# Output and cross-output projections as plain fp32 products, and another plan of weight buffers

**Profiler page.** The page is one execution under the profiler, slowest core; times in us unless marked ns, Lnnn a source line. Parts: engine busy times, 40 slices in busy tenths (PEclk is TensorE's granted clock), DMA queues, the critical chain, the costliest instruction groups (busy, mean ns, idle before and its releaser), DMA issues.

```text
span 354.8 us, 6370 instructions; the slowest of 8 cores (351.1 to 354.8 us)
## 1 busy us (share of the span) xinstructions
PE 329.5 (93%) x2726; PEld 303.9 (86%) x2726; DVE 211.7 (60%) x299; ACT 158.0 (45%) x230; POOL 32.2 (9%) x36
## 2 busy tenths in 40 slices
PE   7796999999998999999988899978799999999991
PEld 5686998899897897899988789978799999999990
DVE  1346387774195892279999996698999920000004
ACT  1455057473207543255487545779589720000001
POOL 0000000000920001000060000240000000111200
PEclk9699899999999986999999999999899999999998
DMA  6999449994307764340794658399999999992001
GB/s 100 335 334 329 179 116 310 290 344 172 118 17 200 274 229 157 120 125 11 261 307 163 259 197 257 126 292 324 342 345 339 347 336 345 346 314 103 2 2 61
DMA packets 13788, 78.30 MB, mean 221 GB/s; under 512 B 1784, under 2 KB 2304, under 8 KB 5824
## 3 DMA queue, kind: packets, MB, share of 16 engines
q1 hardware_dynamic: 13312, 77.21, 65.6%
q0 software_dynamic: 304, 0.66, 0.5%
q10 hardware_dynamic: 144, 0.03, 0.1%
HBM read 76.69 MB, written 1.33 MB: 220 GB/s over the span
## 4 chain that ended last, share of the span: by engine, by line
PE 73%; DVE 17%; ACT 3%; issue 3%; DMA 3%; POOL 1%; SPq 0%; DVEq 0%
PE ps L1142 16%; PE ps L741 14%; PE ps L751 7%; DVE wlo L1156 6%; PE ps L818 6%; PE ps L810 6%; PE ps L927 3%; DMA krg<-w_in 3%; PE ps L928 3%; PE ps L932 2%; DVE a_hl L1416 2%; PE ps L775 2%; PE ps L801 1%; PE ps L1060 1%; PE ps L1083 1%
## 5 line engine op out<-in xcount | busy, mean ns | idle before, releaser
L1156 DVE TENSOR_TENSOR wlo<-raw,whi 128x2048 bf16<-128x2048 f32 x34 | 77.5, 2285 | 11.9 <-ACT whi L499 11.7
L499 ACT ACTIVATE whi<-raw 128x2048 fp32r<-128x2048 f32 (+1 forms) x35 | 64.7, 1858 | 19.8 <-PE ps L751 10.1
L741 PE MATMUL ps<-a_hl,whi 128*128 128x264 f32 x448 | 64.0, 294 | 2.0 <-DVE tmp L1503 2.0
L741 PEld LDWEIGHTS ps<-a_hl,whi 128*128 128x128 f32 x448 | 57.7, 191 | 3.3 <-issue 2.7
L751 PE MATMUL ps<-a_bf,wlo 128*128 128x132 bf16 x448 | 32.3, 224 | 6.0 <-DVE wlo L1156 6.0
L1510 DVE TENSOR_TENSOR tmp<-ps,rstd 128x264 f32<-128x264 f32 x4 | 1.7, 433 | 54.2 <-PE ps L1142 54.2
L751 PEld LDWEIGHTS ps<-a_bf,wlo 128*128 128x128 bf16 x448 | 26.9, 99 | 8.2 <-DVE wlo L1156 4.5
L1142 PE MATMUL ps<-hid,raw 128*128 128x132 f32 x256 | 29.2, 276 | 0.0
L1142 PE MATMUL ps<-hid,raw_mlp 128*128 128x132 f32 x256 | 29.1, 276 | 0.0
L1142 PEld LDWEIGHTS ps<-hid,raw 128*128 128x128 f32 x256 | 29.0, 190 | 0.0
L1142 PEld LDWEIGHTS ps<-hid,raw_mlp 128*128 128x128 f32 x256 | 29.0, 190 | 0.0
(11 more groups left out here) (250 smaller groups left out, 502.3 us busy)
## 6 DMA issues: line engine op xcount, KB each, us to landing
raw<-w_up SPq DMA_DIRECT2D x8, 1024.0 KB, 10.7
raw_mlp<-w_up SPq DMA_DIRECT2D x8, 1024.0 KB, 14.3
raw<-w_dn SPq DMA_DIRECT2D x8, 1024.0 KB, 12.1
raw_mlp<-w_dn SPq DMA_DIRECT2D x8, 1024.0 KB, 11.2
raw<-w_in SPq DMA_DIRECT2D x5, 1024.0 KB, 15.2
raw<-w_mk SPq DMA_DIRECT2D x4, 1024.0 KB, 14.5
raw<-w_mv SPq DMA_DIRECT2D x4, 1024.0 KB, 6.4
raw<-w_out SPq DMA_DIRECT2D x4, 1024.0 KB, 6.3
```

The source lines that it names most:

```text
L499: return act.activation(out, in_, ACT.Copy, scale=scale)
L741: pe.matmul(ps[:, b + m, 0:w], whi[:, s, k, m * P:(m + 1) * P], hl[:, k0 + k].rearrange("p a t -> p (a t)"), start=first and k == 0, stop= ...
L1156: dve.tensor_tensor(wlo[:, c % N_SPLIT], raw_of(c), whi[:, c % N_SPLIT].bitcast(F32), ALU.subtract).then_inc(S("w_lo"), 1)
```

**Timings so far.**

| | before |
|---|---|
| time, median of 3 runs | 355.83 us (355.77 to 356.71) |
| the profiled execution, its own time | 356.58 us |
| its span, slowest core | 354.8 us |
| busy: TensorE / VectorE / ScalarE | 329.5 / 211.7 / 158.0 us |
| share of the chain that ended last: TensorE / VectorE / ScalarE / DMA | 73% / 17% / 3% / 3% |
| moved by DMA | 78.30 MB, mean 221 GB/s |

**Task.**

```python
qa, ka, va, qr, kr, vr, gr = mixer_project(rms_norm(hp, g_mix[l]), w_in[l])
att_o, wk, wv = window_attention_prompt(qa, ka, va, attn_sinks[l])
ret_o, rs = retention_prompt(qr, kr, vr)
hp = hp + mixer_merge(att_o, ret_o, gr, ret_gn_g[l], ret_gn_b[l], w_out[l])     # concatenate([att_o, r * silu(gate)]) @ w_out
mk, mv = memory_kv(mem_prompt, g_mem[l], w_xk[l], w_xv[l])
hp = hp + cross_attend(rms_norm(hp, g_xattn[l]), mk, mv, w_xq[l], w_xo[l])       # softmax(q k) v @ w_xo
hp = hp + sqrelu_mlp(rms_norm(hp, g_mlp[l]), w_up[l], w_down[l])                 # square(relu(xn @ w_up)) @ w_down
```

**Modification.** The eight units out0 to out3 and xo0 to xo3 become plain fp32 products of the raw chunk and `zmix` (the mixed activations; for the cross output its place is filled from PSUM). Their chunks are no longer split, the activations are no longer split for them, and the residual add reads one part from PSUM in place of two. The place of the split activations becomes a raw buffer (4); three more (5, 6, 7) lie in the region of other tiles, and the MLP's hidden tile is moved so that 5, 6 and 7 can be loaded earlier. Every chunk gets its buffer from a table, `homes`. ScalarE makes the rounded copies of xq0, xq1, up0 and up1 earlier in its order, VectorE their remainders ahead of the residual adds of out0 and xo0.

```diff
+NATIVE = [n for n in CHUNKS if n[:2] in ("ou", "xo", "dn")]
+W = {n: i for i, n in enumerate(n for n in CHUNKS if n not in NATIVE)}
+SPLIT = list(W)
+def homes():
+    at = {"v0": 7, "v1": 4}
+    ring = [n for n in CHUNKS if n not in at]
+    memory, mlp = ring.index("mv0"), ring.index("up0")
+    for names, cycle in ((ring[:memory], (0, 1, 2, 3)), (ring[memory:mlp], (4, 2, 3, 0, 1)), (ring[mlp:], (5, 6, 2, 7, 3, 0, 1, 4))):
+        at.update(zip(names, cycle * len(names)))
+    return at
...
-        hid = inside("hid", [P, DFF // P, T], F32, 0)
-        raw_mlp = inside("raw_mlp", [P, N_RAW, KB, CW], F32, 16896)
+        hid = inside("hid", [P, DFF // P, T], F32, 24576)
+        areas = {4: place("raw_4", [P, KB, CW], F32, at=at_b)[0], 5: inside("raw_5", [P, KB, CW], F32, 8192),
+                 6: inside("raw_6", [P, KB, CW], F32, 16384), 7: inside("raw_7", [P, KB, CW], F32, 45056)}
...
             def chunk(name):
                 c = C[name]
-                held = before_in_slot(c)[-1:]
-
-                for b in held:
-                    if CHUNKS[b] in NATIVE:
-                        sp.wait_ge(S("unit_done"), MM[CHUNKS[b]])
+                for b in before_in_home(name)[-1:]:
+                    if b in NATIVE:
+                        sp.wait_ge(S("unit_done"), MM[b])
                     else:
-                        sp.wait_ge(S("w_lo"), b + 1)
-                if not held:
-
-                    if c >= MLP:
-                        sp.wait_ge(S("unit_done"), MM["xo0"])
-                        sp.wait_ge(S("mem_stored"), 32)
+                        sp.wait_ge(S("w_lo"), W[b] + 1)
...
-            for name in CHUNKS[C["mv0"]:]:
+            for name in CHUNKS[C["mv2"]:C["up0"]]:
+                chunk(name)
+            sp.wait_ge(S("unit_done"), MM["mv3"])
+            chunk("up0")
+            chunk("up1")
+            chunk("up2")
+            sp.wait_ge(S("sx_scores"), 1)
+            for name in CHUNKS[C["up3"]:]:
                 chunk(name)
...
             hi("mv2")
-            hi("out0")
-            act.wait_ge(S("mixed"), 1)
-            piece(b_hl[:, 4:8, 0, :], b_bf[:, 4:8, :], zmix[:, 4:8, :])
-            hi("out1")
-            hi("out2")
-            hi("out3")
+            hi("xq0")
+            hi("xq1")
...
             residual_pieces(0, 0, G_X)
-            hi("xq0")
-            residual_pieces(1, 0, G_X)
-            residual_pieces(2, 0, G_X)
-            hi("xq1")
-            residual_pieces(3, 0, G_X)
             hi("xq2")
+            for j in range(1, 4):
+                residual_pieces(j, 0, G_X)
...
-            hi("xo2")
+            hi("up0")
+            act.wait_ge(S("unit_done"), MM["out3"])
             for i in range(2):
-                cross_piece(i)
+                act.wait_ge(S("cross_out"), i + 1)
+                copy(zmix[:, 4 * i:4 * i + 4, 0:P], cross_sums(i)).then_inc(S("cross_kept"), 1)
                 act.wait_ge(S("sx_out"), i + 1)
-                piece(b_hl[:, 4 * i:4 * i + 4, 0, P:T], b_bf[:, 4 * i:4 * i + 4, P:T], sample_sums(i))
-            hi("xo3")
+                copy(zmix[:, 4 * i:4 * i + 4, P:T], sample_sums(i)).then_inc(S("cross_kept"), 1)
+            hi("up1")
             residual_pieces(0, 1, G_MLP)
-            hi("up0")
-            residual_pieces(1, 1, G_MLP)
-            residual_pieces(2, 1, G_MLP)
-            hi("up1")
-            residual_pieces(3, 1, G_MLP)
             hi("up2")
+            for j in range(1, 4):
+                residual_pieces(j, 1, G_MLP)
...
-            operand("ret")
-            for j in range(4):
-                own(f"out{j}", b_hl, b_bf)
+            def plain(name, src, blocks=range(KB)):
+
+                w, b = raw_of(C[name]), bank_pair(name)
+                if blocks[0] == 0:
+                    begin(name)
+                    pe.wait_ge(*raw_ready(C[name]))
+                for m in range(2):
+                    for k in blocks:
+                        mm = pe.matmul(ps[:, b + m, 0:T], w[:, k, m * P:(m + 1) * P], src[:, k, :], start=k == 0, stop=k == KB - 1, skip_group_check=True)
+                if blocks[-1] == KB - 1:
+                    mm.then_inc(S("unit_done"), 1)
+
+            pe.wait_ge(S("win_kept"), 1)
+            pe.wait_ge(S("s_kept"), 1)
+            plain("out0", zmix, range(KB // 2))
+            pe.wait_ge(S("mixed"), 1)
+            plain("out0", zmix, range(KB // 2, KB))
+            for j in range(1, 4):
+                plain(f"out{j}", zmix)
...
-                own(f"xo{j}", b_hl, b_bf)
+                plain(f"xo{j}", zmix)
...
-            lo("out0")
-            lo("out1")
+            lo("xq0")
             mem_kept(2)
-            lo("out2")
+            lo("xq1")
...
                 dve.tensor_tensor(h, pair(name, T), h, ALU.add).then_inc(S("residual"), 1)
-                dve.wait_ge(S("residual"), 8 * n + 2 * j + 1)
-                b = bank_pair(name)
-                dve.tensor_tensor(h, ps[:, b:b + 2, T:2 * T], h, ALU.add).then_inc(S("residual"), 1)
-                dve.wait_ge(S("residual"), 8 * n + 2 * j + 2)
+                dve.wait_ge(S("residual"), 4 * n + j + 1)
...
             added("out0", 0, 0)
-            lo("out3")
             residual_lo(0, G_X, "x")
             added("out1", 0, 1)
+            residual_lo(1, G_X, "x")
             added("out2", 0, 2)
-            residual_lo(1, G_X, "x")
             residual_lo(2, G_X, "x")
-            lo("xq0")
             added("out3", 0, 3)
             residual_lo(3, G_X, "x")
-            lo("xq1")
...
-            lo("xo0")
             mem_kept(3)
-            lo("xo1")
-            cross_lo(0)
-            lo("xo2")
-            sample_lo(0)
-            cross_lo(1)
-            sample_lo(1)
+            lo("up0")
+            lo("up1")
             added("xo0", 1, 0)
-            lo("xo3")
             residual_lo(0, G_MLP, "u")
             added("xo1", 1, 1)
+            residual_lo(1, G_MLP, "u")
             added("xo2", 1, 2)
-            residual_lo(1, G_MLP, "u")
             residual_lo(2, G_MLP, "u")
-            lo("up0")
+            lo("up2")
             added("xo3", 1, 3)
-            lo("up1")
             residual_lo(3, G_MLP, "u")
```

More of the change, by code:

```diff
@@ L51, with before_in_home @@
 WARM = 28
[L54 to L73, removed]
+NATIVE = [n for n in CHUNKS if n[:2] in ("ou", "xo", "dn")]
[8 more added lines that the diff above has]
+    return at
+HOME = homes()
+def before_in_home(name):
+    return [n for n in CHUNKS[:C[name]] if HOME[n] == HOME[name]]
 UNITS = [(n, n if n in C else None) for n in (
@@ L82 @@
 MM = {n: i + 1 for i, n in enumerate(n for n, _ in UNITS if n not in SMALL)}
-USED = {c: MM[USED_BY.get(c, c)] for c in CHUNKS}
+USED = {c: MM[USED_BY.get(c, c)] for c in SPLIT}
 BANKED = [n for n, _ in UNITS if not n.startswith("dn") or n.endswith("_3")]
@@ L103, in banks_read @@
         return "up_summed", int(name[2:]) + 1
[L104 to L110, removed]
+    if name.startswith("dn"):
+        return "residual", 8 + 2 * int(name[2]) + 2
+    return "residual", {"ou": 0, "xo": 4}[name[:2]] + int(name[-1]) + 1
+PIECES = ["own0", "own1", "prev0", "prev1"] + [f"x{j}" for j in range(4)] + [f"u{j}" for j in range(4)]
 PC = {n: i + 1 for i, n in enumerate(PIECES)}
@@ L204, in layer @@
         a_bf, _ = place("a_bf", [P, KB, T], BF16)
[L205 to L209, removed]
+        prev_hl, at_b = place("prev_hl", [P, KB, 2, P], F32R)
+        prev_bf, _ = place("prev_bf", [P, KB, P], BF16)
         tab, _ = place("tab", [P, N_TAB])
@@ L264, in layer @@
         krg = inside("krg", [P, KB, CW], F32, 36864)
-        v0raw = inside("v0raw", [P, KB, CW], F32, 45056)
         pri_kw = [inside(f"pri_kw{i}", [P, RH * RQ], F32, 53376 + 1024 * i) for i in range(2)]
@@ L334, in raw_ready @@
         def raw_ready(c):
-            return S(f"raw_loaded_{slot(c)}"), 16 * (len(before_in_slot(c)) + 1)
+            return S(f"raw_loaded_{HOME[CHUNKS[c]]}"), 16 * (len(before_in_home(CHUNKS[c])) + 1)
         def raw_of(c):
-            if CHUNKS[c] in KEPT:
-                return (v0raw if CHUNKS[c] == "v0" else v1raw)[:]
-            return raw[:, slot(c)] if slot(c) < N_RAW else raw_mlp[:, slot(c) - N_RAW]
+            home = HOME[CHUNKS[c]]
+            return raw[:, home] if home < N_RAW else areas[home][:]
         def cross_sums(i):
@@ L427, in _ @@
             chunk("g1")
-            for name in CHUNKS[C["mk0"]:C["mk3"]]:
-                chunk(name)
+            for j in range(4):
+                chunk(f"mk{j}")
             sp.wait_ge(S("state_summed"), 2)
+            chunk("mv0")
+            chunk("mv1")
             sp.dma_start(kxT[:], io["cross_k"]).then_inc(S("cross_k_loaded"), 16)
-            chunk("mk3")
             sp.wait_ge(S("mem_hi"), 1)
@@ L477, in _ @@
             for j in range(4):
-                pool.wait_ge(S("residual"), 2 * j + 2)
+                pool.wait_ge(S("residual"), j + 1)
                 squared(0, j)
@@ L482, in _ @@
```

(69 more changed lines are left out.)

**Outcome.** New time over old: 1.028, so slower.

The change made the kernel slower: 366.06 us median (363.63 to 367.03) against 355.8 us, a ratio of 1.028 (1.022 to 1.034). The profiled execution took 363.63 us against 356.58, its span 361.8 us against 354.8. The eight cores stand wider apart: 353.1 to 361.8 us, where they stood at 351.1 to 354.8. In some executions of most kernels the cores of one die ran longer at a lower granted clock (up to 404.1 us, at about 0.80), and the times and ratios of the experiments leave these out: 2 of 14 for the kernel before, and 1 of 4, none of 5, 3 of 5 and 5 of 11 for the four kernels in the order of their table.

What follows compares the result with a forecast made beforehand. TensorE was taken as the bound: 5.2 us for dearer products, less 3 and 4.5 us at the edges, gives −2.3; a 7 us stall makes +4.7, a little less for a quick load. Predicted 360.0 us, range 355.5 to 363.5.

Steps and rivals of the forecast that it cites:

- The direction: Whole kernel: slower, chance 0.83, against 0.10 for faster and 0.07 for within 0.3%.
- −3 + 2.6 + 7 = +6.6: Out and query stages: 3 us back at the edges, dearer plain out units, about 7 us of TensorE standing before out2.
- −4.5 + 2.6 = −1.9: xo0 to up4: 4.5 us back because up0 to up2 are split ahead, against dearer plain xo units.
- plain products cost TensorE more: Out and cross-output units: 3.65 us each instead of 3.0, about 5.2 us more for eight.
- the edges give this back: TensorE's waits for VectorE shrink: 3 us back in out and query stages, 4.5 us between 232.25 and 251.20.
- −2.3 us without a stall: Out to up stages: 5.2 us dearer products less 3 and 4.5 us back; if the stall is covered, 353.5 us.
- the two waits for VectorE that the prediction wanted to shrink: TensorE's idle time for late VectorE: 0.95 us before the cross scores, 2.00 us before up4.
- its reason that up0 to up2 are split ahead: Between 232.25 and 251.20: these chunks are now split earlier, which gives 4.5 us back.
- xq1's load stops out2 through VectorE's order: Out stage: load, rounded copy, remainder and add take 10.9 us, out1 hides 3.65, TensorE stands about 7 us.
- the stage of the up products has no such stall because its buffers come free earlier: Up stage: same order as in the out stage, but buffers free earlier, so no stall expected.

Runs made afterwards that it cites:

- the four kernels in the order of their table: Against the change: engine order altered, 360.92 us; extra buffer for xq0, 359.04; cross-sum copies ahead of up0's rounded copy, 365.8; the last two edits together, 356.6.

**Why the prediction was wrong.**

The direction was right and the size was not: forecast were 360.0 us with a range of 355.5 to 363.5, measured 366.06 us.

**The main cause of the slower time** is TensorE standing still between the out units, because VectorE, ahead of the instructions that free PSUM banks, waits for query weights that arrive late. With one more raw buffer, so that xq0 is loaded ahead of the out units and xq1 no longer waits for out0 to end (xq2 and xq3 move up likewise), and with the products and the orders of all engines as in the change, the ratio to the kernel before fell from 1.028 to 1.007: 2.0 of the 2.8 per cent. The stretch from out0 to the cross scores fell with it, on the median core, from 31.5 us to 25.4; before the change it took 25.6. The rest is the same mistake on ScalarE before xo0: with the copies of the cross sums also moved ahead of up0's rounded copy the kernel took 356.6 us, a ratio of 0.999.

The slowest core of the profiled execution, beside the slowest of the kernel before, shows where the forecast and the time part (us, after less before):

| stretch of TensorE | forecast | measured |
|---|---|---|
| up to out0 | 0 | +1.5 |
| out0 to the cross scores | −3 + 2.6 + 7 = +6.6 | +5.9 |
| cross scores to xo0 | 0 | +1.4 |
| xo0 to up4 | −4.5 + 2.6 = −1.9 | +0.1 |
| up4 to the end | 0 | −1.8 |
| together | +4.7 | +7.0 |

**That plain products cost TensorE more: right.** Eight units at 3.65 us in place of 3.0 were forecast. Measured without a gap, in the kernel with both waits mended, the four xo units took 14.4 us (218.75 to 233.15 on one core), 3.60 each, against 2.93 to 3.0 for a split unit. The Trainium skill, in "FP8 and Floating Point Precision", section "TensorE Precision Notes", has a true fp32 product take four passes through the array. The trace agrees: in the kernel before, the sixteen bf16 products of a unit, of the same 132 columns, took 0.92 us (192.04 to 192.96), and four times that, an estimate, is 3.7 us, beside the measured 3.60.

**That the edges give this back: nearly in the stages, not in the time, and not at the waits that were named.** Forecast were −2.3 us without a stall. With both waits mended the stage from out0 to the cross scores took 25.4 us against 25.6, and from xo0 to up4 29.45 against 30.98, in spite of the dearer units: −1.8 us together. But the two waits for VectorE that the prediction wanted to shrink were still there, 0.91 us before the cross scores (0.95 before the change) and 2.01 before up4 (2.00). What had gone between xo0 and up4 were three waits that the prediction did not list: two for VectorE's remainders, which fits its reason that up0 to up2 are split ahead, and one for squares that GpSimd makes. In the kernel before they stood so:

```profile
234.97 0.86 PE L751 MATMUL ps<-a_bf,wlo 128*128 128x132 bf16 x12 [0.98 <-DVE wlo L1156]
238.49 1.17 PE L775 MATMUL ps<-sq,tab 128*128 128x132 f32 x8 [1.00 <-POOL sq L453]
248.09 1.11 PE L751 MATMUL ps<-a_bf,wlo 128*128 128x132 bf16 x16 [1.25 <-DVE wlo L1156]
```

So the term came close in size, while the two waits that it was read from stayed. With both waits mended the stretch from up4 to the end also took about 101.8 us on seven cores, where it had taken 103.3 or more on seven before. Of these 3.3 us the median core's span kept 1.5 (351.0 against 352.5), and out0 began 1 us later there (median start 170.8 against 169.8); the time, that of the slowest core, kept nothing (0.997 to 1.001). Why out0 began later was not tried.

**That xq1's load stops out2 through VectorE's order: right, and somewhat too long.** Forecast was one stall of 7 us before out2: from the end of out0 the load, the rounded copy, the remainder and the add, 10.9 us, less out1's product. Measured on the slowest core, this chain took 9.53 us (176.70, where out0 ended, to 186.23, where out2 began), less 3.87 for out1 is 5.66 us. The load took 4.9 us (the copy started at 181.60) and not 6.3, which made the stall shorter. The stall came in two pieces, 3.20 us before out2 and 2.46 before out1. The second place was not in the forecast: xq0's remainder stands ahead of the read-out of mv2 just as xq1's stands ahead of out0's add. On this core it adds nothing to the sum, as out2 would have waited for xq1's chain all the same. The Trainium skill, in "PSUM — Partial Sum Buffer", section "Engine vs sequencer instructions", calls the queues of ScalarE, VectorE and GpSimd strictly first in, first out. The trace agrees: VectorE idled 4.44 us before xq1's remainder, with out0's add, ready since about 176.7, behind it until 185.75.

**That the stage of the up products has no such stall because its buffers come free earlier: wrong.** This is the step that failed. The prediction followed VectorE's order, and not ScalarE's. up0's load is issued only when TensorE has finished mv3 (219.26 us on the slowest core) and lands 7.1 us later, and the copies that xo0 needs stand behind up0's rounded copy on ScalarE: xo0 began 0.9 to 1.2 us late on four of eight cores. On three of these four the xo units then took 16.3 us instead of 14.65, at a lower granted clock. On the slowest core the two come to 3.0 us, 1.4 before xo0 and 1.7 in the xo units. Moving the copies ahead, with the out stage mended already, brought the ratio from 1.007 to 0.999, 0.8 per cent or about 2.9 us; moving them alone showed no gain (365.8 us), as the out stage still made the slowest core.

**What the sum left out: the clock, and the slowest of eight cores.** A stall was priced as the time it lasts. After the new waits some cores ran at a lower granted clock: with almost the same waits, out2 and out3 took 10.43 us on core 4 and 7.47 us on core 3. The median core's span went from 352.5 to 358.9 us, +6.4; the slowest core's went from 354.8 to 361.8, +7.0, in the profiled run. Of this, 1.5 us had arisen before out0, which began at 172.93 us there against 171.46, though the median start was no later than before (169.3 against 169.8); what set these starts apart was not traced. The median time rose by 10.3 us, since the other three timed runs took 365.2 to 367.0 us. Their slowest cores had a mean granted clock of 0.952, 0.952 and 0.948, and the profiled run's 0.958. That these lower clocks came from the same stalls was not traced in those runs and stays an inference, so the step from +7.0 to +10.3 us stays open.

**What to carry to other kernels.**

When weights lose their early release (in this kernel a plain product holds its buffer until TensorE is done with it, a split one only until its remainder exists), write down for the next chunks when their load can be issued, and then look on every in-order engine at what stands behind the instruction that consumes them, above all reads that free PSUM banks and copies of the next operand. A stall on the path cost its length here and then, on some cores, the clock (1.7 us after a wait of about 1 us, on three of four cores); a kernel timed by its slowest core can pay that as soon as one core does. Less busy time of an engine (here 25 us of VectorE) is no gain by itself: VectorE's idle time ahead of the remainders grew meanwhile from 13.1 us to 32.4, as it waited for rounded copies of late weights.

**What the runs showed of the hardware.**

The clock after a wait was the surprise. The same window of the out stage in the kernel with the change, on core 4 and then on core 3 (length, busy times of the engines, granted clock, DMA share, GB/s):

```profile
173.00:193.40 20.40, 15.64 (x109) 15.38 (x110) 7.73 (x15) 8.42 (x17) 3.99 (x6) 0.83 0.48 159
173.00:193.40 20.40, 14.73 (x128) 14.34 (x128) 8.83 (x13) 9.50 (x15) 3.37 (x5) 1.00 0.36 120
```

The waits between the out units were 2.36 and 3.17 us on core 4, and 2.46 and 3.20 on core 3. Core 4 ran a part of the stage at the lower of the two levels (1.2 GHz against 2.4; 0.83 is the mean), core 3 all of it at full clock. In the same run a wait of 1.17 us before xo0 was followed by a mean clock of 0.89 over the xo units on core 3, and one of 0.87 us on core 7 by full clock. In the kernel before, a wait of 2.00 us ahead of up4 was followed by a slower stretch on seven of eight cores (mean clock 0.78 from 251.2 to 259.0 us on core 2), in the change on two (1.00 from 260.0 to 268.0 on core 3). Which core is hit by a given wait can't be read from these runs.
